# A diffusion transformer layer on 8 cores: the modulation chunks moved into the FFN's phase with the weights standing, and the scan inputs reordered with their biases added by matmuls

**Profile.** The page is one execution under the profiler, slowest core; times in us unless marked ns, Lnnn a source line. Parts: engine busy times, 40 slices in busy tenths (PEclk is TensorE's granted clock), DMA queues, the critical chain, the costliest instruction groups (busy, mean ns, idle before and its releaser), DMA issues. The chain is left out here.

```text
span 2168.4 us, 27110 instructions; the slowest of 8 cores (2154.3 to 2168.4 us)
## 1 busy us (share of the span) xinstructions
PE 1814.4 (84%) x11369; PEld 1510.8 (70%) x11369; DVE 1109.9 (51%) x1882; ACT 617.0 (28%) x912; POOL 132.3 (6%) x116
## 2 busy tenths in 40 slices
PE   5999999999999999999988699964168787755786
PEld 2588888888887888888876488762057777644565
DVE  4743443444534434438611256528956666435665
ACT  3611111021111110214412311144244444314554
POOL 0400000000000000000000000002411211001000
PEclk8999999999999999999999899957579999878899
DMA  9331131122221312301111321110000000039692
GB/s 294 109 117 60 57 107 59 68 88 78 88 70 66 118 59 68 97 30 36 44 59 49 106 70 36 68 73 0 0 2 2 2 2 2 6 111 336 230 297 93
DMA packets 43257, 176.39 MB, mean 81 GB/s; under 512 B 6112, under 2 KB 9984, under 8 KB 35712
## 3 DMA queue, kind: packets, MB, share of 16 engines
q1 hardware_dynamic: 43136, 174.66, 24.2%
HBM read 169.10 MB, written 5.54 MB: 81 GB/s over the span
## 5 line engine op out<-in xcount | busy, mean ns | idle before, releaser
L166 PE MATMUL ffn_ps<-h_lo,ffn_w_hi 128*128 128x512 f32 (+1 forms) x1184 | 418.8, 354 | 3.1 <-DVE ffn_w_lo L613 3.1
L167 PE MATMUL ffn_ps<-h_hi,ffn_w_lo 128*128 128x512 f32 (+1 forms) x1184 | 418.0, 353 | 0.0
L168 PE MATMUL ffn_ps<-h_hi,ffn_w_hi 128*128 128x512 f32 (+1 forms) x1184 | 417.5, 353 | 0.0
L166 PEld LDWEIGHTS ffn_ps<-h_lo,ffn_w_hi 128*128 128x128 f32 x1184 | 224.9, 190 | 34.3 <-DVE ffn_w_lo L613 3.4
L168 PEld LDWEIGHTS ffn_ps<-h_hi,ffn_w_hi 128*128 128x128 f32 x1184 | 224.6, 190 | 30.5
L167 PEld LDWEIGHTS ffn_ps<-h_hi,ffn_w_lo 128*128 128x128 f32 x1184 | 224.7, 190 | 30.3 <-issue 0.2
L743 DVE TENSOR_TENSOR ffn_a_whole<-ffn_a_whole,ffn_ps 128x512 f32<-128x512 f32 (+1 forms) x66 | 39.5, 599 | 351.2 <-PE ffn_ps L168 350.0
L756 DVE SCALAR_TENSOR_TENSOR first<-ffn_ps,gate,first 128x512 f32<-128x512 f32 (+1 forms) x264 | 170.5, 659 | 87.1 <-PE ffn_ps L168 87.0
L166 PE MATMUL ffn_ps<-ffn_a_lo,ffn_w_hi 128*128 128x512 f32 (+1 forms) x528 | 189.7, 359 | 19.2 <-DVE first L756 19.0
L167 PE MATMUL ffn_ps<-ffn_a_hi,ffn_w_lo 128*128 128x512 f32 (+1 forms) x528 | 188.1, 356 | 0.0
L168 PE MATMUL ffn_ps<-ffn_a_hi,ffn_w_hi 128*128 128x512 f32 (+1 forms) x528 | 188.0, 356 | 0.0
(11 more groups left out here) (388 smaller groups left out, 3204.7 us busy)
## 6 DMA issues: line engine op xcount, KB each, us to landing
ffn_raw<-in_w_ffn_dram SPq DMA_DIRECT2D x66, 512.0 KB, 4.7
first<-in_w_gu_dram SPq DMA_DIRECT2D x17, 1024.0 KB, 6.2
ffn_squares<-in_w_ada_late_dram SPq DMA_DIRECT2D x32, 512.0 KB, 3.7
row<-in_w_ada_late_dram SPq DMA_DIRECT2D x32, 512.0 KB, 3.7
ada_ada_w<-in_w_ada_dram SPq DMA_DIRECT2D x6, 2048.0 KB, 19.1
projection_raw<-in_w_rw_dram SPq DMA_DIRECT2D x15, 512.0 KB, 5.2
first<-in_w_gate_dram SPq DMA_DIRECT2D x6, 1024.0 KB, 18.8
first<-in_w_down_dram SPq DMA_DIRECT2D x6, 1024.0 KB, 6.7
```

The source lines that it names most:

```text
L166: pe.matmul(out, whi, alo, start=start, stop=False)
L167: pe.matmul(out, wlo, ahi, start=False, stop=False)
L168: return pe.matmul(out, whi, ahi, start=False, stop=stop)
```

**Old kernel.**

| | before |
|---|---|
| time, median of 3 (lowest to highest) | 2189.01 us (2182.66 to 2210.84) |
| the profiled execution's own time | 2170.2 us |
| span of its slowest core, from first to last instruction | 2168.4 us |
| TensorE busy | 1814.4 us (84%) |
| VectorE busy | 1109.9 us (51%) |
| ScalarE busy | 617.0 us (28%) |
| GpSimd busy | 132.3 us (6%) |
| mean granted clock of TensorE | 0.929 |

**Task.**

```python
def modulated_norm(x, g, mod, i):
    return rmsnorm(x, g) * (1 + mod[i + 1]) + mod[i]

def swiglu(h, wg, wu, wd):
    return (jax.nn.silu(h @ wg) * (h @ wu)) @ wd

mod_x = (jax.nn.silu(c) @ w_ada[l] + b_ada[l]).reshape(B, N_MOD, D_MODEL)...
mod_c = (jax.nn.silu(c_ctx) @ w_ada[l] + b_ada[l]).reshape(N_MOD, D_MODEL)
x  = x  + 0.5 * mod_x[2] * swiglu(modulated_norm(x,  norm_ffn1[l], mod_x, 0), ffn1_wg[l], ffn1_wu[l], ffn1_wd[l])
xc = xc + 0.5 * mod_c[2] * swiglu(modulated_norm(xc, norm_ffn1[l], mod_c, 0), ffn1_wg[l], ffn1_wu[l], ffn1_wd[l])
px = modulated_norm(x,  norm_mix[l], mod_x, 3) @ w_in[l]
pc = modulated_norm(xc, norm_mix[l], mod_c, 3) @ w_in[l]
# neighbourhood attention heads, and RWKV-7 heads whose inputs are, per token:
w_log = -softplus(-(w0 + einsum(tanh(wl), w_up))) - 0.5
decay = exp(-exp(w_log))
a = sigmoid(a0 + einsum(al, a_up))
kk = k * k_k;  kk = kk * rsqrt(max(sum(kk * kk), 1e-12))
k_dir = k * (1 + (a - 1) * k_a)
# scans in both directions, merge, out projection, second SwiGLU, final rmsnorm
```

**Modification.** The phases `const` and `opening` are gone. Their work stands in the FFN's phase. The six chunks of `w_ada` now stand in TensorE as weights, 128 x 128 at a time, and the two conditioning vectors move: 32 products with two columns per chunk, whose result is already turned. Four chunks go ahead of the FFN's first matmul; the other two, which hold the gate, go between matmuls of its first two units. The loads of x and of the chunks begin with the parameters' load; the chunks lie where the FFN's split weights and activations come later, so the first of these wait for the products. The normalised columns of all three blocks are written in the new phase.

In `scan_inputs` the biases w0 and a0 are turned once and added by a second matmul into the same bank (13 rows standing, the identity's columns repeated as moving operand); ScalarE takes the sigmoid straight from the bank. All projections of w come first, between the key norms' matmuls; those of a come after the value transposes. The value copies are shared by ScalarE and VectorE. The exponential of the running sum without its own token is read shifted by one token from the running sum, in place of a subtraction on VectorE.

```diff
--- before.py
+++ after.py
@@ -204,240 +204,6 @@
-def load_constants(nc, k):
...
-def opening(nc, k, hi, lo, xn, spare, ahead):
...
@@ -493,8 +259,11 @@
     SQ = 4
     with Phase(nc, "ffn1") as ph:
         raw = ahead.buf
-        wh = ph.sb("w_hi", [P, RING, KT, P], F32R)
-        wl = ph.sb("w_lo", [P, RING, KT, P], F32R)
+
+        with ExitStack() as early:
+            ada_w = early.enter_context(nc.sbuf_tensor("ffn1_ada_w", [P, 3, KT, BANK], F32))
+        PLACE = (0, 1, 0, 2, 1, 2)
+        w_ring = ph.sb("w", [P, RING // 2, 2, 2, KT, P], F32R)
...
         @block.sync
         def _(sp):
+            sp.dma_start(k.par[:], k.d_par).then_inc(par_loaded, 16)
+            def tokens(b):
+                cols = columns_of(b)
+                sp.dma_start(k.x[:, :, cols], k.d_x[:, :, cols]).then_inc(x_loaded[b], 16)
+
+            def chunk(i):
+                at = PLACE[i]
+                if at in PLACE[:i]:
+                    sp.wait_ge(mods_made, i - PLACE[:i][::-1].index(at))
+                if i == 3:
+                    for h in range(2):
+                        cols = slice(h * BANK // 2, (h + 1) * BANK // 2)
+                        sp.dma_start(ada_w[:, at, :, cols], k.d_w_ada[i][:, :, cols]).then_inc(chunk_loaded[3 + h], 16)
+                else:
+                    sp.dma_start(ada_w[:, at], k.d_w_ada[i]).then_inc(chunk_loaded[i + (i > 3)], 16)
+
+            for b in range(nb):
+                chunk(b)
+                tokens(b)
+            chunk(3)
+            ahead.load(sp)
+            chunk(4)
+            chunk(5)
+
             def rows(m):
...
+                if m < 2:
+
+                    sp.wait_ge(g_ready, nb * KT)
                 if m in (0, BOTH):
...
                 act.wait_ge(*used(n - RING))
+            else:
+                act.wait_ge(mods_made, 3 if n < 2 else 5)
             ahead.wait(act, n, loaded)
-            act.copy(wh[:, n % RING], raw[:, n % RAW]).then_inc(hi_done, 1)
...
+                if g == 0 and u == 0:
+                    act.wait_ge(mods_made, CHUNKS)
                 act.copy(ah[:, u // nb, t0:t0 + tn], aw[:, u % 2, 0:tn]).then_inc(ah_ready, 1)
                 for j in due(u):
...
+            c0 = PAR["c"][0]
+            act.wait_ge(par_loaded, 32)
+            act.activation(sc[:].rearrange("p t v -> p v t"), k.par[:, c0:c0 + 2 * KT].rearrange("p (v t) -> p v t", v=2),
+                           ACT.Silu).then_inc(silu_ready, 1)
+            for kt in range(KT):
+                square(0, kt)
+            root(0)
+            for kt in range(KT):
+                square(1, kt)
+            for kt in range(KT):
+                square(2, kt)
+            root(1)
             for n in range(2):
                 split_hi(act, n)
-            for n in range(LATER):
-                normed(act, k, hi, xn, 1 + n // KT, n % KT, aw[:, n % 2], n, norm_hi, norm_lo)
-            act.wait_ge(norm_lo, LATER)
+            act.wait_ge(mod_ready, 2)
+            for n in range(KT):
+                first_normed(n)
+            for n in range(KT, 2 * KT):
+                if n == KT + 4:
+                    root(2)
+                first_normed(n)
+            for n in range(2 * KT, nb * KT):
+                first_normed(n)
+            act.wait_ge(norm_lo, nb * KT)
...
+            def first_scaled(i, kt):
+                dve.wait_ge(rstd_ready, i + 1)
+                cols = columns_of(i)
+                dve.tensor_tensor(xn[:, kt, cols], k.x[:, kt, cols], rstd[:, 0:cols.stop - cols.start], ALU.mult).then_inc(g_ready, 1)
+
+            def mods(i):
+                b0, first = PAR["b_ada"][0], i * TILES
+                dve.wait_ge(mods_made, i + 1)
+                dve.tensor_tensor(k.mod[:, first:first + TILES, :],
+                                  ps[:, MOD_BANK + i % 2, 0:2 * TILES].rearrange("p (t v) -> p t v", v=2),
+                                  k.par[:, first + b0:first + b0 + TILES].unsqueeze(2).to_broadcast([P, TILES, 2]),
+                                  ALU.add).then_inc(mods_out, 1)
...
 
+            s0 = CORE["switch"][0]
+            dve.wait_ge(par_loaded, 32)
+            dve.tensor_copy(k.switch[:], k.core[:, s0:s0 + NO + 1])
+            for kt in range(KT):
+                summed(0, kt)
+            inverse(0)
+            for kt in range(KT):
+                first_scaled(0, kt)
+            mods(0)
+            for kt in range(KT):
+                summed(1, kt)
+            mods(1)
+            inverse(1)
+            for kt in range(KT):
+                summed(2, kt)
+            mods(2)
+            for kt in range(4):
+                first_scaled(1, kt)
+            mods(3)
+            dve.wait_ge(mods_out, 4)
+            for v in range(2):
+                gain(dve, k, 0, v, "norm_ffn1", 1).then_inc(mod_ready, 1)
             for n in range(2):
                 split_lo(dve, n)
-            for n in range(LATER):
-                remainder(dve, k, hi, lo, xn, 1 + n // KT, n % KT, aw[:, n % 2], n, h_ready, norm_hi, norm_lo)
+            dve.wait_ge(mod_ready, 2)
+            for n in range(KT):
+                first_low(n)
+                if n >= 4:
+                    first_scaled(1, n)
+            inverse(2)
+            for n in range(KT):
+                first_low(KT + n)
+                if n >= 4:
+                    first_scaled(2, 2 * (n - 4))
+                    first_scaled(2, 2 * (n - 4) + 1)
+            mods(4)
+            for n in range(KT):
+                first_low(2 * KT + n)
+            mods(5)
+            dve.wait_ge(mods_out, CHUNKS)
+            for v in range(2):
+                dve.tensor_scalar(k.gate[:, v, :], k.mod[:, 2 * KT:3 * KT, v], 0.5, None, ALU.mult).then_inc(gate_made, 1)
+            dve.wait_ge(gate_made, 2)
             for g in range(rounds):
                 for u in range(units - (g == LAST)):
                     whole(g, u)
...
+            def chunk(i):
+
+                if i >= 2:
+                    pe.wait_ge(mods_out, i - 1)
+                for t in range(TILES):
+                    if t == 0 or i == 3 and t == TILES // 2:
+                        pe.wait_ge(chunk_loaded[i + (i > 3) + (t > 0)], 16)
+                    for kt in range(KT):
+                        mm = pe.matmul(ps[:, MOD_BANK + i % 2, 2 * t:2 * t + 2], ada_w[:, PLACE[i], kt, t * P:(t + 1) * P],
+                                       sc[:, kt], start=kt == 0, stop=kt == KT - 1)
+                mm.then_inc(mods_made, 1)
...
+                    if g == 0 and half == 0 and u < 2:
+                        chunk(4 + u)
 
...
+                    if g == 0 and y == 0:
+                        pe.wait_ge(mods_out, CHUNKS)
+                        pe.wait_ge(mean_ready, nb)
...
+            pe.wait_ge(silu_ready, 1)
+            chunk(0)
+            mean_square(0)
+            chunk(1)
+            mean_square(1)
+            chunk(2)
+            mean_square(2)
+            chunk(3)
             for g in range(LAST):
                 for u in range(units):
...
         bsum = ph.sb("bonus_in", [P, HP, CH])
         ps = ph.psum(8)
 
...
+            def sigmoid(q, hp):
+                for b, (t0, tn) in enumerate(BL):
+                    i = z_of(q, hp, b)
+                    act.wait_ge(z_ready, i + 1)
+                    act.activation((log_w, k.beta)[q][:, hp, t0:t0 + tn], ps[:, i % Z_BANKS, 0:tn], ACT.Sigmoid).then_inc(
+                        sig_ready, 1)
+
+            def exact(hp):
+
+                act.wait_ge(sig_ready, NB * (HP + hp + 1))
                 if hp >= 2:
                     act.wait_ge(e_used, 3 * (hp - 1))
                 act.activation(e[:, hp % 2], k.beta[:, hp], ACT.Identity, bias=rest[:, hp:hp + 1],
                                scale=par("k_a", hp)).then_inc(ka_ready, 1)
 
-            factor(0)
+            act.activation(lora_w, lora_w, ACT.Tanh).then_inc(tanh_ready, 1)
+            for hp in range(HP):
+                act.activation(k.alpha[:, hp], k.kappa[:, hp], ACT.Square, scale=par("k_k", hp)).then_inc(sq_ready, 1)
+            for hp in range(HP):
+                sigmoid(0, hp)
+            act.activation(k.gate_in, k.gate_in, ACT.Sigmoid)
+            act.wait_ge(kk_inv, 1)
+            act.activation(kk[:, 1], kk[:, 1], ACT.Sqrt).then_inc(kk_root, 1)
+            act.wait_ge(kk_root, 1)
+            for c in range(0, SLOTS, 2):
+                if c < 2 * HP:
+                    hp = c // 2
+                    act.copy(k.alpha[:, hp].rearrange("p (c h f) -> p c h f", h=2, f=HD),
+                             kk[:, 1, hp * 2 * SLOTS:(hp + 1) * 2 * SLOTS].rearrange("p (c h) -> p c h", h=2).unsqueeze(3).to_broadcast(
+                                 [P, SLOTS, 2, HD])).then_inc(kk_rstd, 1)
+                act.wait_ge(vt_ready, c + 1)
+                act.copy(k.v_tok[:, c], ps[:, V_BANK].rearrange("p (t f) -> p t f", f=P)).then_inc(vt_even, 1)
+            act.wait_ge(vt_odd, SLOTS // 2)
+            act.wait_ge(rest_ready, 1)
```

(118 more changed lines are left out.)

312 lines of the change are left out of this document (55 added, 257 removed).

**After the run.** Change in run time: +3.8%.

The changed kernel takes 2269.74 us (median, 2257.81 to 2278.62), the kernel before beside it 2199.93 us. The ratio is 1.038, 95% interval 1.0295 to 1.0466: it is slower, by about 83 us.

The account below looks back on a forecast made before the run. The change was taken to act where TensorE- or VectorE-bound stretches begin, VectorE bounding the scan inputs' second half. Opening 9 us later, scan inputs 4 us gained: +5 us on 2189, predicted 2192 us, range 2160 to 2215.

Parts of the forecast that it names:

- the price of the projections ahead of the loop: Scan inputs: doubled projections, partly moved ahead of VectorE's loop, cost 28 us, less or more by 15, at an in-between clock.
- The gain of the loop: Scan inputs, second half: VectorE saves 32 us, from bias additions (19), subtractions (7.5) and waits for late projections (some 6).
- a second step that missed: Scan inputs as a whole: 32 us saved against a price of 28, so 4 us gained, uncertain in both directions.
- the chunks' price: Opening: each chunk of two-column modulation products runs at the low clock, 64 x 0.21 = 13.4 us, against 6.95.
- the sum: Opening: FFN starts 9 us earlier, two chunks inside it cost 14 to 27 us; together 5 to 17 us later, say 9.
- the front: Scan inputs: the projections standing ahead of VectorE's loop, priced at 28 us, less or more by 15.

**Why the prediction was wrong.**

**The main cause.** TensorE ran the scan inputs at half clock. The change adds each bias by a product whose standing operand has 13 rows, right behind each product of the projections; from 1437 to 1500 us the granted clock was 0.50, TensorE busy in all but 4 of 63 us, and a block of four projecting products, four bias products and the key norms took 19.0 us. The stage went from 157 us to between 207 and 222. With nothing altered but the depth of the bias products (128 rows, 115 of them zeros) the clock was 0.83 and 1.00 in two windows and 0.79 over the first 40 us, the stage took 168 us and the kernel's ratio fell from 1.038 to 1.017. With the key norms' narrow matmuls moved away instead, the clock stayed at 0.50 and the stage at 207 to 218 us. So it is the 13 rows. On the mean of the eight cores, each in its own profiled trace, the changed kernel was 20.3 us late when this phase began, lost 60.7 us in it and 5.5 us behind it. The new function alone in the old kernel gave a ratio of 1.0271, the new opening alone 1.0068: 3.4% together, beside 3.8% measured for the change, whose interval (2.95 to 4.66%) holds it.

**The step that failed: the price of the projections ahead of the loop.** The prediction said that the doubled projections ahead of VectorE's loop cost 28 us, give or take 15, with a clock between the two levels. They cost 70.8 us (the loop begins 115.7 us behind the stage's start, before 44.9). Where 128-row products gave the clock back they cost 71.2 − 44.9 = 26.3 us, near the forecast. Some of this nearness is luck. The forecast took 64 more records at 0.43 us, though 16 of them have 128 columns only: eight records of one projection took 2.80 us before, so 64 are 22.4 us. And turning the biases takes 3 us more ahead of the mark: from the end of the phase before, it is 74.7 − 45.2 = 29.5 us. So the amount of work was nearly right, and the clock was not: the prediction knew from the trace that two moving columns leave TensorE at 0.50 however busy it is, and asked this of the chunks of the opening, but took the bias products for wide ones, since they have 512 columns. It looked at one of a product's sizes and not at the rows. A smaller part is not the clock: with 13 rows in turn a product of 512 columns came every 2.00 us at the low level, with 128 rows throughout every 1.71.

**The gain of the loop: right in sign, too large.** Forecast was that VectorE saves 32 us by losing bias additions, subtractions and waits. The loop took 111.8 us before and 106.0 in the changed kernel; with both operands filled out, 97.0, so 14.8 us are gained of 32. VectorE's idle time in the loop went only from 11.2 to 10.2 us, where 6 us of waits had been counted as saved. The rest is, as read from the trace of that kernel, a collision with GpSimd: over the four pairs, the first product of the running form, the scaling, the bonus product and the running sum took 9.91 + 14.51 + 4.61 + 17.94 = 46.97 us before and 7.54 + 14.52 + 11.61 + 24.92 = 58.59 us then, 11.6 us more; 26.5 us of removed instructions less 11.6 are 14.9. The bias additions had read PSUM and ran beside GpSimd's products at 0.69 us each; what follows them now reads and writes SBUF, and beside GpSimd a running sum takes 7.10 us instead of 3.61, in three pairs of four where it was one. No run moved these instructions apart, so the sum of lengths is shown, and the exchange is a reading of it. The Trainium skill, "SBUF — State Buffer", section "Who interferes with whom", says that a VectorE instruction with two SBUF inputs contends with a GpSimd instruction that reads SBUF; the trace agrees (0.28 us became 3.77, 3.61 became 7.10). This is a second step that missed: with both operands filled out the stage was still 14.7 us longer than before on core 4 (29.5 − 14.8), where the forecast had it 4 us shorter.

**The opening: the chunks' price right, the sum too low.** The forecast was 13.4 us for a chunk of two-column products, a first FFN matmul near 77 us, and FFN work 5 to 17 us later, say 9. The chunk took 13.8 us and the matmul came at 77.0 to 77.8. The two chunks inside the FFN took 11.06 + 11.60 = 22.7 us, within the 14 to 27 forecast. The first addition came 16 to 27 us later over the cores, 22.7 on core 4, against the 9 forecast. The start and the two chunks make −9.2 + 22.7 = 13.5 us of it. What was left out is what the chunks do to their neighbours: wide matmuls behind them ran at the low level for some 5 us each time, and so did the FFN's first ones, 0.43 us apart until 83.2 us, where before they were 0.23 us apart from the first. These 16 us at nearly half the rate are, as an estimate, 7 us more. The phase of the scan inputs then began 20.3 us later on the mean of the cores (10 to 29), and with the opening changed alone the kernel lost about 15 us. With 128 moving columns the late chunks took 7.31 us at 1.00 and the first addition came back to 144 to 147 us; the change then lost 2.6% instead of 3.8%, though the two intervals overlap.

**The clock.** A busy TensorE was not enough for the high level in these traces: 21.00 us without a gap with two moving columns (100 records, in the kernel before) and 50.00 us without a gap with half the products at 13 rows (121 records) both stood at 0.50. With both operands filled out, the first projections of the scan inputs went from 0.50 to 1.00 at 1420.9 us, while they ran. The Trainium skill, "TensorE: Matmul & The Clock Gate", section "What's actually happening", has it that the array is throttled by default and activity releases the throttle. This last trace agrees.

**The range.** The range of 2160 to 2215 allowed 15 us either way for the front. The clock is no such spread: it is one of two levels for a stretch, and the case with the low one through nearly the whole front, 43 us more than forecast, should have stood in the text as the strongest way to slower, with a chance of its own.

**What stays open.** With the bias products 128 rows deep and the chunks' moving operand 128 columns wide, the ratio is 1.007. In its traces, against those of the kernel before, the phase of the scan inputs begins between 12 us earlier and 4 us later (the FFN's first addition between 5.0 us earlier and 1.0 later), the phase itself is 14.3 to 14.7 us longer on every core, and what follows is 1 to 12 us longer. No run isolates this last part; in the changed kernel it was 14 us on the slowest core. Why 13 rows cost time at an equal clock is open as well.

**What to carry to other kernels.**

Before a product is priced, look at its rows as well as its moving columns. Here 13 rows in every second product kept a fully busy stretch at half clock, its 128-row products included, and so did two moving columns in a stretch of their own. So where such products fill or interleave a stretch, work out its price at half clock too, give that case a chance, and ask what filling out costs: here zeros in 115 rows and a moving operand repeated 64 times took no time that shows and gave back 38 to 53 us of one stage and 19 to 28 us ahead of the FFN's first addition. Before work is taken off VectorE, see what runs beside it: an instruction that reads PSUM beside a busy GpSimd may be covering time that the next SBUF instruction will lose.

**What the runs showed of the hardware.**

- A stretch of alternating 128-row and 13-row products, 512 columns each, kept the granted clock at 0.50 with TensorE busy 50.00 of 50.00 us; with 128 rows in both it was 0.83 and 1.00 in two windows, and 0.79 over the first 40 us, where two-column products stand in between.
- 64 records in float32 with two moving columns took 13.78 us at the low level, and 11.06 and 11.60 us where they started high and dropped; with 128 columns 7.31 us, at 1.00. More columns took less time.
- Products of 512 columns came every 1.71 us at a granted 0.50 and every 0.87 us at 1.00; where every second one had 13 rows, every 2.00 and 1.05 us at the same levels.
- Behind a chunk of two-column products, wide matmuls ran at the low level for some 5 us (0.52 and 0.53 on the mean of 6 us).
- The granted clock column reads 1.00 from 12 to 83 us in the trace of the changed kernel, though chunks took 13.78 us there, 0.21 us a record as at 0.50. In that trace the spacing of the records is the better guide up to the column's first change.
- Beside a product of GpSimd, a running sum over 1664 columns took 7.10 us instead of 3.61, and a 128-column sum 3.77 instead of 0.28; an addition that reads PSUM kept its 0.69.
